# Moving the marking of picked keys from GpSimd to VectorE, with an earlier route and list in an expert-retrieval block

### What does this kernel compute?

```python
# 8 heads, 128 keys per half, 16384 experts, top 16; 64 tokens per core
s1 = einsum('bshd,hkd->bshk', q[..., :half], sub_keys1); s2 = ...
v1, i1 = top_k(s1, 16); v2, i2 = top_k(s2, 16)
cand = v1[..., :, None] + v2[..., None, :]
sc, ci = top_k(cand, 16)
eidx = take(i1, ci // 16) * 128 + take(i2, ci % 16)     # picked expert
gate = softmax(sc)
act = einsum('cd,chkd->chk', xc, expert_u[eidx])
y = einsum('chk,chkd->cd', gate * gelu(act), expert_v[eidx])
```

### What was edited?

- The first keys of picks (hot_a) are marked by VectorE, 16 picks in one instruction beside the second keys, in place of 16 GpSimd instructions per pair. The first keys by token (hot_t) are marked by VectorE in one instruction in place of 64 on GpSimd.
- hot_t holds two tokens in its 128 partitions, so that one product of 128 rows gives the gates of two tokens; the rows of gate_t outside a token's own are zero. There are 32 gate products in place of 64.
- The route of pair 1 runs ahead of slot 0, those of pairs 2 and 3 after slots 1 and 7 in place of 7 and 12. Tallies, transposes, look-ups and the list indices come some slots earlier. The look-ups rotate through four banks in place of two, and the sum over keys is taken in two parts.
- The list steps begin after slots 30, 33, 36, 40, 44, 48 and 52 in place of 34, 37, 40, 43, 46, 49 and 52. The late modulation blocks come one slot later.

```diff
--- before.py
+++ after.py
@@ -86,14 +86,20 @@
 EXPERTS = KEYS * KEYS
 HOTG = 4
 HOTS = MERGE // HOTG
-TOKG = 8
-SPAN = 96
-ROUTE_AT = {2: 1, 7: 2, 12: 3}
-EXP_AT = {3: 1, 8: 2, 13: 3}
-GATES_AT = {5: 1, 10: 2, 15: 3}
-LIST_AT = (34, 37, 40, 43, 46, 49, 52)
+LOOK_BANK = (4, 5, 2, 3)
+BOTH = TOK // 2
+PAIRG = 8
+ROUTE_AT = {1: 2, 7: 3}
+EXP_AT = {2: 2, 8: 3}
+GATES_AT = {0: 1, 4: 2, 10: 3}
+MARK_AT = {3: 0, 11: 1}
+TALLY_AT = {5: 0, 13: 1}
+TURN_AT = {6: (0, 1), 8: (2, 3), 14: (4, 5), 16: (6, 7)}
+LOOK_AT = {17: (0, 1), 18: (2, 3), 20: (4, 5, 6, 7)}
+FIND_AT = {19: (0, 1, 2, 3), 21: (4, 5, 6, 7)}
+LIST_AT = (30, 33, 36, 40, 44, 48, 52)
 PLACES = 4
-STEP = {name: i + 1 for i, name in enumerate(("places", "list_indices", "keys_by_token", "found", "own_indices", "own_gates",
+STEP = {name: i + 1 for i, name in enumerate(("places", "list_indices", "found", "own_indices", "own_gates",
                                               "last_indices", "gates_by_token", "list_gates"))}
 
 
@@ -107,7 +113,7 @@
...
@@ -229,13 +235,13 @@
         w_all = at("w_all", 79.5, [P, 2, TOK])
         hot_a = at("hot_a", 117, [P, MERGE, KEYS])
         hot_b = at("hot_b", 133, [P, MERGE, KEYS])
-        hot_t = at("hot_t", 117, [P, TOK, KEYS])
+        hot_t = at("hot_t", 117, [P, BOTH, KEYS])
         turned = at("turned", 165, [P, MERGE, P])
         uT = at("uT", 165, [P, 2, ND, P])
         listed = [at(f"listed{i}", kb, [P, 2, D]) for i, kb in enumerate((64, 90.5, 173, 149))]
         rank_key = at("rank_key", 84, [P, KEYS])
         place_of = at("place_of", 84.5, [P, 2, KEYS])
-        gate_all = at("gate_all", 88, [P, TOK, LISTED])
+        gate_all = at("gate_all", 88, [P, 2, BOTH, LISTED])
         base_a = at("base_a", 89.78125, [P, 1])
         jota = at("jota", 89.8125, [P, LISTED])
         own_gate = at("own_gate", 90.125, [P, MERGE])
...
@@ -473,27 +477,6 @@
                 nc.gpsimd.iota(base_a[:], pattern=[[0, 1]], base=KEYS, channel_multiplier=KEYS,
                                allow_small_or_imprecise_dtypes=True).then_inc(s_lut, 1)
 
-            def mark_first(g):
-
-                pool.wait_ge(s_eidx, PLAIN + g + 1)
-                pool.wait_ge(s_lut, 4)
-                for r in range(g * TOPK, (g + 1) * TOPK):
-                    last = nc.gpsimd.tensor_scalar(hot_a[:, r, :], asc[:], parts[:, 0, r:r + 1], None, ALU.is_equal)
-                last.then_inc(s_hot_a, 1)
-
-            def mark_tokens(c):
-
-                if c == 0:
-                    pool.wait_ge(s_lists, STEP["keys_by_token"])
-                    pool.wait_ge(s_tally, 2)
-                    pool.wait_ge(s_hot_p, HOTS)
-                if c == TOK // TOKG // 2:
-                    pool.wait_ge(s_lists, STEP["found"])
-                for t in range(c * TOKG, (c + 1) * TOKG):
-                    last = nc.gpsimd.tensor_scalar(hot_t[0:SPAN, t, :], asc[0:SPAN, :], by_tok[0:SPAN, 0, t:t + 1], None,
-                                                   ALU.is_equal)
-                last.then_inc(s_hot_t, 1)
-
             def gather_listed(j):
 
                 if j == 0:
@@ -526,15 +509,10 @@
                 if n == NB - 1:
                     number_tables()
                 if n == 17:
-                    mark_first(0)
-                    nc.gpsimd.memset(by_tok[:], 0.0).then_inc(s_clear, 1)
-                if n == 21:
-                    mark_first(1)
+                    nc.gpsimd.memset(gate_t[:], 0.0).then_inc(s_clear, 1)
+                if n == 20:
+                    pool.wait_ge(s_eidx, RPAIRS)
                     nc.gpsimd.memset(listed[1][:, 1, :], 0.0).then_inc(s_clear, 1)
-                if 28 <= n < 32:
-                    mark_tokens(n - 28)
-                if 33 <= n < 37:
-                    mark_tokens(n - 29)
                 if n in LIST_AT:
                     gather_listed(LIST_AT.index(n))
 
@@ -678,6 +656,7 @@
             picks_exp(0)
             query(2)
             query(3)
+            picks_exp(1)
             def turned_keys(q):
 
                 act.wait_ge(s_hot_p, q + 1)
@@ -718,11 +697,8 @@
                 a.activation(wd[:, n % NWD, :], fold[:, 0:TOK], ACT.Copy, scale=wg[:, col]).then_inc(s_wd, 1)
                 if n in EXP_AT:
                     picks_exp(EXP_AT[n])
-                if n == 13:
-                    for q in range(HOTS // 2):
-                        turned_keys(q)
-                if n == 18:
-                    for q in range(HOTS // 2, HOTS):
+                if n - 1 in TURN_AT:
+                    for q in TURN_AT[n - 1]:
                         turned_keys(q)
                 if n - 1 in LIST_AT:
                     turned_u(LIST_AT.index(n - 1))
@@ -1008,12 +984,15 @@
                 link(v.reciprocal(gsum[:, 1:2], gsum[:, 0:1]))
                 v.tensor_scalar(gate[:, p, :], gexp[:, 1, :], gsum[:, 1:2], None, ALU.mult).then_inc(s_gate, 1)
 
-            def mark_second(g):
+            def mark_keys(g):
 
                 dve.wait_ge(s_lut, 4)
+                dve.wait_ge(s_sc, RPAIRS)
                 r = slice(g * TOPK, (g + 1) * TOPK)
-                v.tensor_tensor(hot_b[:, r, :], parts[:, 1, r].unsqueeze(2).to_broadcast([P, TOPK, KEYS]),
-                                asc[:].unsqueeze(1).to_broadcast([P, TOPK, KEYS]), ALU.is_equal).then_inc(s_hot_b, 1)
+                for s, marks in enumerate((hot_a, hot_b)):
+                    last = v.tensor_tensor(marks[:, r, :], parts[:, s, r].unsqueeze(2).to_broadcast([P, TOPK, KEYS]),
+                                           asc[:].unsqueeze(1).to_broadcast([P, TOPK, KEYS]), ALU.is_equal)
+                last.then_inc(s_marked, 1)
 
             def list_places():
 
@@ -1031,26 +1010,25 @@
                 link(v.tensor_tensor(top_at[:], top_at[:], top8[:], ALU.subtract))
                 v.tensor_scalar(list_idx[:], top_at[:], base_a[:], None, ALU.add).then_inc(s_lists, 1)
 
-            def by_token(q, signal):
-
-                for e in range(2):
-                    part = slice(e * TOK, e * TOK + MERGE)
-                    last = v.tensor_copy(by_tok[part, q, :], bank[6][part, q * TOK:(q + 1) * TOK])
-                return last
-
             def look(q):
 
                 dve.wait_ge(s_look, q + 1)
                 r = slice(q * HOTG, (q + 1) * HOTG)
-                v.tensor_tensor(hot_b[:, r, :], bank[4 + q % 2][:].rearrange("p (i n) -> p i n", i=HOTG), hot_b[:, r, :],
+                v.tensor_tensor(hot_b[:, r, :], bank[LOOK_BANK[q % 4]][:].rearrange("p (i n) -> p i n", i=HOTG), hot_b[:, r, :],
                                 ALU.mult).then_inc(s_found, 1)
 
+            def find(qs):
+
+                for q in qs:
+                    look(q)
+                dve.wait_ge(s_found, qs[-1] + 1)
+                r = slice(qs[0] * HOTG, (qs[-1] + 1) * HOTG)
+                link(v.tensor_reduce(found[:, r], hot_b[:, r, :], AX_X, ALU.add))
+
             def split_picks():
 
-                dve.wait_ge(s_found, HOTS)
-                v.tensor_reduce(found[:], hot_b[:], AX_X, ALU.add).then_inc(s_lists, 1)
+                v.tensor_scalar(in_list[:], found[:], LISTED + 0.5, None, ALU.is_lt).then_inc(s_lists, 1)
                 dve.wait_ge(s_lists, STEP["found"])
-                link(v.tensor_scalar(in_list[:], found[:], LISTED + 0.5, None, ALU.is_lt))
                 v.scalar_tensor_tensor(eidx2[:], in_list[:], float(EXPERTS), number[:], ALU.mult, ALU.add).then_inc(s_lists, 1)
                 v.scalar_tensor_tensor(own_gate[:], in_list[:], 0.5, gate[:, PLAIN:RPAIRS, :].rearrange("p h k -> p (h k)"),
                                        ALU.is_lt, ALU.mult).then_inc(s_lists, 1)
@@ -1059,16 +1037,26 @@
                 v.tensor_scalar(last_idx[:, 0, :], last_picks, 2.0, None, ALU.mult)
                 v.tensor_scalar(last_idx[:, 1, :], last_picks, 2.0, 1.0, ALU.mult, ALU.add).then_inc(s_lists, 1)
 
+            def mark_tokens():
+
+                dve.wait_ge(s_hot_p, HOTS)
+                v.tensor_tensor(hot_t[:], by_tok[:, 0, :].unsqueeze(2).to_broadcast([P, BOTH, KEYS]),
+                                asc[:].unsqueeze(1).to_broadcast([P, BOTH, KEYS]), ALU.is_equal)
+
             def list_gates():
 
                 dve.wait_ge(s_tok_p, 2)
-                by_token(1, None)
-                link(by_token(2, None))
-                shape = [SPAN, TOK, LISTED]
-                link(v.tensor_tensor(gate_t[0:SPAN], by_tok[0:SPAN, 1, :].unsqueeze(2).to_broadcast(shape),
-                                     jota[0:SPAN, :].unsqueeze(1).to_broadcast(shape), ALU.is_equal))
-                v.tensor_tensor(gate_t[0:SPAN], gate_t[0:SPAN], by_tok[0:SPAN, 2, :].unsqueeze(2).to_broadcast(shape), ALU.mult
-                                ).then_inc(s_lists, 1)
+                link(v.tensor_copy(by_tok[:, 1:3, :], bank[6][:, BOTH:3 * BOTH].rearrange("p (q t) -> p q t", q=2)))
+                dve.wait_ge(s_clear, 1)
+                shape = [TOK, BOTH, LISTED]
+                for u in range(2):
```

(105 more changed lines are left out.)

### Where does the old version spend its time?

How to read it: one execution, slowest core, us unless ns; L and a number is a source line. 1 busy time by engine, 2 the same in 40 slices (tenths; PEclk the granted TensorE clock), 3 DMA queues, 4 the chain that set the end, 5 groups by cost and what they waited for, 6 DMA issues and landing times.

```text
span 431.8 us, 4394 instructions; the slowest of 8 cores (425.2 to 431.8 us)
## 1 busy us (share of the span) xinstructions
PE 311.7 (72%) x1465; PEld 170.4 (39%) x1465; DVE 242.6 (56%) x483; ACT 117.3 (27%) x321; POOL 180.2 (42%) x201
## 2 busy tenths in 40 slices
PE   1546999998457668451451647792899999987995
PEld 0546945343112235210110516270466656543521
DVE  3879367384943118059999532479961143444562
ACT  2260122043001113142361161401230013543453
POOL 4051100000000000711539796499999954763360
PEclk9999859699959969956756698596555556999799
DMA  7999999999999999999997395984145399999981
GB/s 222 317 346 339 335 326 344 330 348 334 326 341 337 346 340 340 349 348 318 338 345 278 91 295 153 316 313 154 49 150 179 129 298 324 332 341 343 320 284 58
DMA packets 19148, 122.80 MB, mean 284 GB/s; under 512 B 3637, under 2 KB 3909, under 8 KB 4929
## 3 DMA queue, kind: packets, MB, share of 16 engines
q0 software_dynamic: 10656, 63.06, 43.8%
q1 hardware_dynamic: 8290, 59.30, 40.7%
q10 hardware_dynamic: 180, 0.16, 0.1%
HBM read 133.65 MB, written 0.26 MB: 310 GB/s over the span
## 4 chain that ended last, share of the span: by engine, by line
PE 51%; DVE 16%; DMA 16%; POOL 10%; issue 3%; ACT 3%; SPq 0%; DVEq 0%; POOLq 0%
PE bank L1135 46%; DMA raw<-in_expert_uv,eidx 10%; POOL hot_a L481 6%; DMA ring<-in_wstream 6%; DVE mod L770 5%; POOL raw L521 4%; PE bank L1185 2%; DVE prod L1091 2%; PE bank L1459 1%; DVE found L1051 1%; DVE xw L820 1%; PE bank L1421 1%; PE bank L1349 1%; DVE sqx L828 0%; ACT junk L631 0%
## 5 line engine op out<-in xcount | busy, mean ns | idle before, releaser
L1091 DVE SCALAR_TENSOR_TENSOR prod<-raw,xn2d 128x1024 f32<-128x1024 f32 x64 | 78.9, 1234 | 74.8 <-DMA raw<-in_expert_uv,eidx 57.4
L1135 PE MATMUL bank<-raw,wd 128*64 128x512 f32 x256 | 87.2, 796 | 40.8 <-ACT wd L718 39.4
L521 POOL DMA_INDIRECT raw<-in_expert_uv,eidx x32 | 36.4, 1138 | 164.4 <-DVE eidx L994 118.9
L770 DVE SCALAR_TENSOR_TENSOR mod<-ring,csm,mod 128x512 f32<-128x512 f32 (+1 forms) x64 | 66.3, 1036 | 5.9 <-DMA mod<-in_b_ada 2.8
L1135 PEld LDWEIGHTS bank<-raw,wd 128*64 128x64 f32 x256 | 18.4, 169 | 81.8 <-ACT wd L718 60.3
L493 POOL TENSOR_SCALAR hot_t<-asc,by_tok 96x128 f32<-96x128 f32 x64 | 49.8, 792 | 0.3
L524 POOL DMA_INDIRECT raw<-in_expert_uv,eidx x29 | 33.7, 1161 | 27.6 <-PE bank L1135 22.3
L707 ACT ACTIVATE gel<-actv 128x1 f32<-128x1 f32 x64 | 12.7, 198 | 101.3 <-DVE prod L1091 98.9
L1135 PEld LDWEIGHTS bank<-gate_t,hot_t 96*128 96x128 f32 x128 | 27.9, 331 | 12.9 <-issue 12.9
L1135 PE MATMUL bank<-gate_t,hot_t 96*128 96x7 f32 x128 | 28.7, 361 | 0.0
L1135 PE MATMUL bank<-ring,xw 128*64 128x512 f32 (+1 forms) x80 | 26.8, 697 | 0.0
(11 more groups left out here) (246 smaller groups left out, 435.0 us busy)
## 6 DMA issues: line engine op xcount, KB each, us to landing
ring<-in_wstream SPq DMA_DIRECT2D x50, 1024.0 KB, 17.6
latw<-in_lat_w SPq DMA_DIRECT2D x2, 832.0 KB, 25.5
tab<-in_tab SPq DMA_DIRECT2D x1, 1571.5 KB, 37.4
xa<-in_xa_rest SPq DMA_DIRECT2D x1, 1536.0 KB, 20.2
key_sb<-in_keys SPq DMA_DIRECT2D x1, 1024.0 KB, 20.6
raw<-in_expert_uv,eidx POOLq DMA_INDIRECT x61
xa<-in_xa_first SPq DMA_DIRECT2D x1, 512.0 KB, 8.6
wkT<-in_k_upT SPq DMA_DIRECT2D x1, 256.0 KB, 36.3
```

The source lines that it names most:

```text
L521: nc.gpsimd.indirect_dma_start(target, None, expert_uv, index).then_inc(s_got[n % NB], 16)
L770: last = v.scalar_tensor_tensor(m, rows_in, csm[:, 2, k:k + 1], m, ALU.mult, ALU.add)
L1091: v.scalar_tensor_tensor(prod[:], raw[:, n % NB, 0, :], 1.0, xn2d[:].rearrange("p e n -> p (e n)"), ALU.mult, ALU.mult, accum_out=actv[:, ...
L1135: return nc.tensor.matmul(o, l, r, start=bool(first), stop=bool(last))
```

### How long did it take before?

| | us |
|---|---|
| median of 3 runs | 433.06 (431.54 to 434.0) |
| the profiled execution | 433.62 |
| its span, slowest core | 431.8 (cores 425.2 to 431.8) |

### What was expected?

After 205 us DMA (326 GB/s) and TensorE set the pace, with GpSimd's marks starving DMA between. Of 47.5 us missing, 9 us stay with TensorE and 1 or 2 us with VectorE's chain: 433 - 37 = 396 us, range 382 to 413.

### What happened to the run time?

Change in run time: -8.6%.

The median went from 432.71 us (four executions, one more than above) to 395.85 us (393.2 to 397.24), a ratio of 0.914 with a 95% interval of 0.9083 to 0.9197. The profiled execution took 396.53 us, its slowest core 394.8 us.

The account below looks back on a forecast made before the run.

Parts of the forecast that it names:

- two stretches in which transfers were missing: 225 to 265 us and 285 to 345 us: DMA at 203 and 150 GB/s while GpSimd marks keys, against 326 GB/s.
- the first stretch 15.1 us: 225 to 265 us: at 326 GB/s its transfers would take 24.9 of 40 us, so 15.1 us are missing.
- the second 32.4 less 9 us: 285 to 345 us: 32.4 us missing, less 9 us as TensorE's remaining 37 us exceed DMA's 27.6 us.
- a tighter chain of routes and list on VectorE: Chain from routes to list on VectorE: 1 or 2 us more, taken off the gain.
- the missing transfers (47.5 us): Both starved stretches together: 15.1 + 32.4 = 47.5 us, not all of which can come back.
- TensorE's product time only as a limit to what comes back: From 285 us: TensorE's 50.70 us less 14 us is 37 us, 9 us above DMA's 27.6 us.
- TensorE's saving of 14 us of busy time: Gate products from 285 us: 64 become 32, half of 28.7 us, so about 14 us less TensorE work.
- The way in which the forecast saw the gain used up: VectorE and TensorE wait mutually, list steps at lower clock (55.47 to about 73 us): about 437 us; slower 0.04.
- VectorE could take the marks: Marks on VectorE: 2.3 us per 128x2048; two more and one of twice the size add about 9 us.

### Why was the prediction right, and which of its steps was not?

The forecast was 396 us with a range of 382 to 413 us, and the kernel took 395.85 us. The total and the place of the gain were right. The way in which the gain was shared out was not.

**Right: the time lay in two stretches in which transfers were missing.** Before, DMA moved 203 GB/s from 225 to 265 us and 150 GB/s from 285 to 345 us, where 326 GB/s was to be had; after, it moves 309 and 302. At 326 GB/s the refilled transfers are worth 40 x 106/326 = 13.0 us and 60 x 152/326 = 28.0 us. From 265 to 285 us the rate fell from 309 to 211 GB/s, which gives 20 x 98/326 = 6.0 us back. That leaves 35.0 us, beside 36.9 us measured. Both kernels move nearly the same bytes (122.80 and 122.72 MB), so this sum tells where the time was regained and not by what.

**Partly luck: how close the total came.** The forecast gave the first stretch 15.1 us, the second 32.4 less 9 us, and took off 1 or 2 us for a tighter chain of routes and list on VectorE. Measured are 13.0 us and 28.0 us, less the 6.0 us of the stretch between them, for which the forecast had no term. The misses nearly cancel.

**Wrong: the sum laid all of the missing transfers (47.5 us) on GpSimd's marks, and took TensorE's product time only as a limit to what comes back.** By its own sum, moving the marks with all 64 products kept leaves 50.70 us of TensorE work where DMA needs 27.6 us, so 47.5 - 23.1 - 1.5 = 22.9 us should come off by the marks alone. With the marks moved to VectorE and nothing else changed, the kernel took 427.6 us (ratio 0.984), a gain of 7.5 us. With two tokens to a gate product and the marks left on GpSimd it took 419.8 us (0.963), with both at the slots of before 404.7 us (0.927).

The main cause of the outcome is thus the pair of them: from 285 to 345 us the gathers were held twice, by GpSimd, which issues them behind its marks, and by TensorE, which gives the buffers back only as its slots get through between the gate products, one slot in 5.4 us. Undoing either part of the full change shows it best: with 64 products again the kernel took 423.3 us (0.972), with idle marks put back on GpSimd 430.3 us (0.988), so that some 25 and 32 us of the 36.9 us are lost. The other way round, apart the two parts gain 7.5 and 15.6 us, together 31.3 us, 8 us more than the sum, uncertain by some 5 us. The 15.6 us are not TensorE's alone, as two tokens in one mark also took 20 us of marks off GpSimd (29.8 us in place of 49.8). With the marks gone alone, GpSimd's wait for TensorE rose from 22.3 to 51.8 us and TensorE's unbroken piece of the chain stayed at 47.0 us. Four look-up banks in place of two, and a sum over keys in two parts, are in the 15.6 and the 31.3 us and were not tried apart; they stayed in place when the 64 products were put back.

**Right in size, but not all that the halving brings: TensorE's saving of 14 us of busy time (half of 28.7 us).** The busy time did halve, to 14.4 us. The unbroken piece of the chain went from 47.0 to 23.7 us: four groups of 16 product instructions fewer, 3.5 us each, are 14 us of it, and the rest is work that now runs elsewhere. Over the whole kernel TensorE was busy for 311.7 us before and 293.5 us after, 18.2 us less, and idle for 120.1 and 101.3 us. So about half of the gain is TensorE's work, most of it the products (14.3 us), and the other half is idle time of TensorE. Putting the 64 products back into the full change cost some 25 us, and not all of that is product time. With half of them left out again the kernel took 411.4 us (0.944): some 12 us of the 25 are product time, and some 13 us stay with what else came back, a second mark of hot_t on VectorE, products in eight slots in place of four, and a later copy of their result. These were not taken apart.

The clock has a part in this that was not measured by itself. A slot's four instructions take 2.0 us at a granted clock of 0.50, against 1.1 us at 1.00. In the kernel before, the clock was at 0.50 from 305 to 363 us; after, it rises from 0.50 to 0.91 in the stretch from 310 to 325 us, right behind the products. That the products themselves keep the clock low was not shown, and one trace speaks against it: in the run with 64 products beside all other parts of the change the clock was 1.00 from 323 to 325 us, in the midst of the products, and a group of 16 of their instructions took 1.95 us in place of 3.58. The way in which the forecast saw the gain used up, with TensorE at the lower clock through the list steps, did not come about: after, the clock is 0.77 from 285 to 345 us and 0.98 from there on.

The page "TensorE: Matmul & The Clock Gate" of the Trainium skill, in the section "The HAM clock gate", gives 1.2 GHz as the idle state and 2.4 GHz as the busy one. The trace agrees on the two levels, but not on when they are granted: before, it counts the engine busy for 46.96 of the 47 us from 305 us, all of them at the lower level, and the measurement decides. Its section "LDWEIGHTS (loading the stationary operand)" says that the load's time follows the columns, not the rows. The trace agrees: 331 ns for 96 rows and 330 ns for 128. A product instruction took 361 ns with 96 rows and 7 columns and 374 ns with 128 rows and 14 columns, so packing a second token into the idle rows halves the time.

**Right: VectorE could take the marks.** A mark of 128x2048 took 2286 ns and the one of twice that 4421 ns, as forecast from the second keys' mark of 2285 ns. The Trainium skill's "GPSIMD Engine Reference", section "Performance versus the Vector engine", gives 2293 ns for an add of 2048 fp32 elements on VectorE; the trace agrees.

**The earlier routes and list, and the new places of the list steps**, are the rest: 0.927 at the slots of before against 0.914, some 6 us, uncertain by 4 us. With only the list steps put back the kernel took 400.4 us; its interval overlaps that of the full change, so the share of that part stays open.

### What carries over to other kernels?

Where DMA starves, list every engine that a transfer waits for (its issuer, and whoever gives the buffer back) and measure each in that stretch; removing one hold can show little while the other stands (here 7.5 us for the marks alone, and some 32 us when they were put back beside the full change). Ask of small matrix products how many there are, not how small they are: here idle rows of the loaded operand were room for a second product at 13 ns more per instruction. Marking work was better placed in one large instruction on an engine with slack (4.4 us) than in 64 small ones on the engine that issues the gathers (49.8 us).

### What was not expected of the hardware?

- The same small mark on GpSimd, written to a spare tile, took 590 ns at the least and 812 ns on average; the one that ran from 286.3 to 291.9 us took 5601 ns, and VectorE's hot_t mark of 4420 ns, with two inputs from SBUF, began at 287.1 us. This is the answer for that tile in the kernel with idle marks (count, then min/median/max in ns):

```profile
L491 POOL TENSOR_SCALAR spare<-asc,parts x3: 1329/1592/5601, 284.8 to 291.9; 96x128 f32<-96x128 f32 x3
```

  The Trainium skill's "GPSIMD Engine Reference", section "Specifications", says that GpSimd shares its SBUF interfaces with VectorE and that they contend when an instruction of VectorE has two SBUF inputs; this row agrees. In the kernel before, the seven marks beside a VectorE instruction of about the same length with one input, the sum over keys (4420 ns, from 290.1 us), were not held up:

```profile
L493 POOL TENSOR_SCALAR hot_t<-asc,by_tok x7: 590/591/623, 289.6 to 294.4; 96x128 f32<-96x128 f32 x7
```

  So what the marks cost on GpSimd seems to depend on what VectorE did beside them; no run was made for this.
- In the kernel before, TensorE stayed at 0.50 of its clock for the whole of the 47 us from 305 us, in which it had no gap.
- Two tokens to a product cost next to nothing per instruction: 374 ns with 14 columns and 128 rows, 361 ns with 7 columns and 96 rows.
